# The modulation products c·W moved from VectorE multiply-adds to TensorE column tiles

### Which function is being tuned?

```python
def second_block(x, c, ...):
    c_act = jax.nn.silu(c)
    for layer in range(DEPTH):            # DEPTH = 2
        ...
        x = sandwich(x, c_act, mixer, ..., mod_w[layer, 0], mod_b[layer, 0])
        x = sandwich(x, c_act, mlp, ..., mod_w[layer, 1], mod_b[layer, 1])

def sandwich(x, c_act, sublayer, g_pre, g_post, w_mod, b_mod):
    shift, scale, gate = jnp.split(c_act @ w_mod + b_mod, 3, axis=-1)
    h = rms_norm_2(x, g_pre) * (1 + scale[:, None]) + shift[:, None]
    return x + gate[:, None] * rms_norm_2(sublayer(h), g_post)
```

### What was edited?

The product goes to TensorE. Each block of 128 x 1024 is now the moving operand of four plain fp32 matmuls whose stationary operand is 128 x 32 (the column `c[k]` repeated 32 times, made once at the start as `c_columns`). The four write rows 0-31, 32-63, 64-95 and 96-127 of 256 columns in one of the two banks of `outs`, and eight blocks accumulate there. Then VectorE copies the 128 x 256 result to a tile, TensorE transposes it in two halves, and VectorE picks every 32nd column. The slot of the block is freed by TensorE, with the semaphore `w_read`.

```diff
+        c_wide = sb("c_columns", [P, KD, 32])
...
         def mod_unit(me, l, i, free):
...
-            acc = T2[:, 4 + 2 * (i // KD % 2):6 + 2 * (i // KD % 2), :].rearrange("p t n -> p (t n)")
+            half = (i // KD) % 2
...
-            read = me.tick("dve_step")
-            me.raw_free[s_] = ("dve_step", read)
-            if me.dve:
-                me.dve.wait_ge(w_landed[s_], landed)
+            read = me.tick("w_read")
+            me.raw_free[s_] = ("w_read", read)
+            if me.pe:
+                me.pe.wait_ge(w_landed[s_], landed)
                 if k == 0:
-                    me.dve.wait_ge(sem["dve_step"], free)
-                    me.dve.wait_ge(sem["act_step"], me.c_ready)
-                    me.dve.tensor_scalar(acc, W32[:, s_, :], c_act[:, 0:1], None, ALU.mult).then_inc(sem["dve_step"], 1)
-                else:
-                    me.dve.wait_ge(sem["dve_step"], me.mod_last)
-                    me.dve.scalar_tensor_tensor(acc, W32[:, s_, :], c_act[:, k:k + 1], acc, ALU.mult,
-                                                ALU.add).then_inc(sem["dve_step"], 1)
-            me.mod_last = read
+                    me.pe.wait_ge(sem["dve_step"], free)
+                for j in range(4):
+                    last = mm(me, O[32 * j:32 * j + 32, half, 0:256], c_wide[:, k, :],
+                              W32[:, s_, 256 * j:256 * j + 256], k == 0, k == KD - 1)
+                last.then_inc(sem["w_read"], 1)
             return read
 
         def mod_out(me, l, i, read):
...
-            summed, made = me.tick("pe_step"), me.tick("dve_step")
+            kept, turned, made = me.tick("dve_step"), me.tick("pe_step"), me.tick("dve_step")
+            if me.dve:
+                me.dve.wait_ge(sem["w_read"], read)
+                me.dve.tensor_copy(T[:, 2, 0:256], O[:, half, 0:256]).then_inc(sem["dve_step"], 1)
             if me.pe:
-                me.pe.wait_ge(sem["dve_step"], read)
-                for t in range(8):
-                    last = mm(me, Q[:, 0, t:t + 1], acc[:, t * P:(t + 1) * P], M["ones"][:, 0:1])
+                me.pe.wait_ge(sem["dve_step"], kept)
+                for h in range(2):
+                    last = me.pe.transpose(Q[:, 0, h * P:(h + 1) * P], T[:, 2, h * P:(h + 1) * P], M["ident"])
                 last.then_inc(sem["pe_step"], 1)
             if me.dve:
-                me.dve.wait_ge(sem["pe_step"], summed)
-                me.dve.tensor_copy(MD[:, n:n + 8], Q[:, 0, 0:8]).then_inc(sem["dve_step"], 1)
+                me.dve.wait_ge(sem["pe_step"], turned)
+                me.dve.tensor_copy(MD[:, n:n + 8].rearrange("p (j h) -> p h j", h=2),
+                                   Q[:, 0, 0:256].rearrange("p (h c) -> p h c", h=2)[:, :, 0:P:32]
+                                   ).then_inc(sem["dve_step"], 1)
             return made
...
-            me.c_ready = me.tick("act_step")
+            silu, wide = me.tick("act_step"), me.tick("dve_step")
             if me.act:
                 me.act.wait_ge(sem["c_landed"], 32)
                 me.act.activation(c_act, c_act, ACT.Silu).then_inc(sem["act_step"], 1)
+            if me.dve:
+                me.dve.wait_ge(sem["c_landed"], 32)
+                me.dve.wait_ge(sem["act_step"], silu)
+                me.dve.tensor_copy(c_wide[:], c_act.unsqueeze(2).broadcast_to([P, KD, 32])).then_inc(sem["dve_step"], 1)
```

More of the change, by code:

```diff
@@ L430, in mod_out @@
             half, n = (i // KD) % 2, 48 * l + 8 * (i // KD)
-            acc = T2[:, 4 + 2 * half:6 + 2 * half, :].rearrange("p t n -> p (t n)")
-            summed, made = me.tick("pe_step"), me.tick("dve_step")
+            kept, turned, made = me.tick("dve_step"), me.tick("pe_step"), me.tick("dve_step")
+            if me.dve:
+                me.dve.wait_ge(sem["w_read"], read)
+                me.dve.tensor_copy(T[:, 2, 0:256], O[:, half, 0:256]).then_inc(sem["dve_step"], 1)
             if me.pe:
-                me.pe.wait_ge(sem["dve_step"], read)
-                for t in range(8):
-                    last = mm(me, Q[:, 0, t:t + 1], acc[:, t * P:(t + 1) * P], M["ones"][:, 0:1])
+                me.pe.wait_ge(sem["dve_step"], kept)
+                for h in range(2):
+                    last = me.pe.transpose(Q[:, 0, h * P:(h + 1) * P], T[:, 2, h * P:(h + 1) * P], M["ident"])
                 last.then_inc(sem["pe_step"], 1)
             if me.dve:
-                me.dve.wait_ge(sem["pe_step"], summed)
-                me.dve.tensor_copy(MD[:, n:n + 8], Q[:, 0, 0:8]).then_inc(sem["dve_step"], 1)
+                me.dve.wait_ge(sem["pe_step"], turned)
+                me.dve.tensor_copy(MD[:, n:n + 8].rearrange("p (j h) -> p h j", h=2),
+                                   Q[:, 0, 0:256].rearrange("p (h c) -> p h c", h=2)[:, :, 0:P:32]
+                                   ).then_inc(sem["dve_step"], 1)
             return made
```

### What does the profiler show before the change?

One profiled execution on the slowest core, in us unless ns is written; L12 is line 12 of the kernel. 1 busy time (PEld: TensorE's weight loads), 2 busy tenths in 40 slices (PEclk: granted clock), 3 DMA queues, 4 the chain that ended last, 5 costly groups with the idle time before them and its releaser, 6 DMA issues.

```text
span 4055.7 us, 44073 instructions
## 1 busy us (share of the span) xinstructions
PE 3671.5 (91%) x17621; PEld 2812.2 (69%) x17621; DVE 1733.3 (43%) x2395; ACT 1002.4 (25%) x1943; POOL 1899.6 (47%) x1218
## 2 busy tenths in 40 slices
PE   7899887999989998879999799998899889979998
PEld 5677675777666776657776576775688667657875
DVE  3454423867135553247672444223633143225341
ACT  1244213212033331232111444332201023212010
POOL 3343552666533435526665243433466533335663
PEclk8999999999989999999999799999899989989999
DMA  4112221555311213215552122221233222122332
GB/s 124 56 58 58 88 79 47 178 174 164 88 57 53 64 51 90 80 54 171 166 164 76 42 70 61 70 55 52 83 99 92 77 66 58 47 68 78 94 91 60
DMA packets 578690, 345.14 MB, mean 85 GB/s; under 512 B 15935, under 2 KB 561976, under 8 KB 578488
## 3 DMA queue, kind: packets, MB, share of 16 engines
q1 hardware_dynamic: 574541, 337.34, 28.8%
q10 hardware_dynamic: 3947, 4.99, 0.4%
HBM read 340.14 MB, written 2.14 MB: 84 GB/s over the span
## 4 chain that ended last, share of the span: by engine, by line
PE 77%; DVE 9%; ACT 6%; POOL 3%; issue 2%; DMA 2%; SPq 0%; ACTq 0%; DVEq 0%; POOLq 0%
PE gemm L215 20%; PE gemm L217 19%; PE gemm L216 19%; PE outs L296 7%; PE scores L296 5%; POOL w_low L202 2%; DMA w_raw<-in_f_w_up 2%; PE gemm L252 1%; PE scores L1403 1%; PE gemm L253 1%; PE gemm L254 1%; POOL w_high L200 1%; DVE work L423 1%; DVE work L1392 1%; ACT tiles L592 1%
## 5 line engine op out<-in xcount | busy, mean ns | idle before, releaser
L200 POOL CAST w_high<-w_raw 128x1024 fp32r<-128x1024 f32 (+3 forms) x585 | 571.8, 977 | 2034.5 <-PE gemm L217 1586.9
L202 POOL TENSOR_TENSOR w_low<-w_raw,w_high 128x1024 fp32r<-128x1024 f32 (+3 forms) x585 | 1254.2, 2144 | 46.8
L215 PE MATMUL gemm<-x_high,w_high 128*128 128x512 f32 x2584 | 1048.3, 406 | 73.9 <-POOL w_low L202 56.4
L216 PE MATMUL gemm<-x_low,w_high 128*128 128x512 f32 x2584 | 1022.7, 396 | 0.0
L217 PE MATMUL gemm<-x_high,w_low 128*128 128x512 f32 x2584 | 1021.7, 395 | 0.0
L215 PEld LDWEIGHTS gemm<-x_high,w_high 128*128 128x128 f32 x2584 | 495.3, 192 | 210.4 <-POOL w_low L202 70.9
L215 PE MATMUL gemm<-split_tiles,w_high 128*128 128x512 f32 (+1 forms) x1456 | 577.4, 397 | 27.8 <-DVE split_tiles L529 9.5
L217 PEld LDWEIGHTS gemm<-x_high,w_low 128*128 128x128 f32 x2584 | 493.9, 191 | 108.4 <-issue 0.8
L216 PEld LDWEIGHTS gemm<-x_low,w_high 128*128 128x128 f32 x2584 | 494.8, 191 | 102.6 <-issue 4.0
L216 PE MATMUL gemm<-split_tiles,w_high 128*128 128x512 f32 (+1 forms) x1456 | 564.7, 388 | 0.0
L217 PE MATMUL gemm<-split_tiles,w_low 128*128 128x512 f32 (+1 forms) x1456 | 564.3, 388 | 0.0
(11 more groups left out here) (342 smaller groups left out, 3707.3 us busy)
## 6 DMA issues: line engine op xcount, KB each, us to landing
w_raw<-in_mod_w SPq DMA_DIRECT2D x96, 512.0 KB, 3.7
w_raw<-in_mlp_w SPq DMA_DIRECT2D x96, 512.0 KB, 4.0
w_raw<-in_w_in SPq DMA_DIRECT2D x88, 512.0 KB, 3.8
w_raw<-in_f_w_up SPq DMA_DIRECT2D x88, 512.0 KB, 4.9
w_raw<-in_e_w_in SPq DMA_DIRECT2D x48, 512.0 KB, 3.9
w_raw<-in_o_w_in SPq DMA_DIRECT2D x30, 512.0 KB, 3.9
w_raw<-in_w_branch SPq DMA_DIRECT2D x48, 256.0 KB, 2.7
w_raw<-in_mlp_w SPq DMA_DIRECT2D x32, 384.0 KB, 3.4
```

Of the source, the lines that this page charges most:

```text
L200: me.pool.tensor_copy(WH[:, h, 0:n], W32[:, s, 0:n]).then_inc(sem["pool_done"], 1)
L202: me.pool.tensor_tensor(WL[:, h, 0:n], W32[:, s, 0:n], WH[:, h, 0:n].bitcast(F32), ALU.subtract).then_inc(sem["w_split"], 1)
L215: me.pe.matmul(o, wh, hi, start=begin and k == 0, stop=False)
L216: me.pe.matmul(o, wh, lo, start=False, stop=False)
```

### How fast was the old version?

| | |
|---|---|
| time, median of 3 | 4062.52 us (4057.59 to 4062.63) |
| profiled execution: time, span | 4057.59 us, 4055.7 us |
| granted TensorE clock, mean | 0.957 |
| PE busy | 3671.5 us (91%) |
| DVE busy | 1733.3 us (43%) |
| POOL busy | 1899.6 us (47%) |
| ACT busy | 1002.4 us (25%) |
| multiply-adds of mod_w (L423) | 177.4 us, 84 instructions |

### What was predicted before the run?

TensorE was taken to set the pace while the modulation weights are multiplied. Blocks +46, sums -22, copy and transposes +11 and waits -15 made +20 us, 4082 us, with a range of 4058 to 4108 us.

### Did it help?

New time over old: 1.0062, so slower.

The changed kernel took 4087.85 us (median of 6, 4080.68 to 4095.93) against 4062.57 us before: ratio 1.0062, 95% interval 1.0047 to 1.0079. That is 25 us slower, where +20 us was forecast.

A forecast was written before the change was run, and what follows sets the result against it.

The forecast's parts named there:

- TensorE sets the pace; VectorE's 177 us of multiply-adds bring back only what TensorE waits for: Modulation-weight stretches of both layers: TensorE is the bound, and VectorE's 177.4 us in 84 instructions run beside it.
- The four column groups run side by side: Four 32-column matmuls of each block on TensorE overlap; if they did not, the kernel would take about 4200 us.
- A block costs 0.48 us, 46 us in all: TensorE's added narrow matmuls: 0.48 us for each of 96 units with the stagger, +46 us.
- the streaming of 256 columns (0.43 us): In each block on TensorE: two fp32 records of one group, 0.21 us for 256 elements, together about 0.43 us.
- a stagger: Offset between the four column groups of a block, included in the 0.48 us taken for a unit.
- 15 us of waits come back: TensorE's first matmul of a unit waits 26 us in all over both layers' modulation stretches; 15 us were expected back.
- the start of the stage: Some of the 26 us of TensorE's waits belongs to it, so only 15 us were expected back.
- They come from weight slots freed late, a bank freed late and a slowed GpSimd: The three ways VectorE's multiply-adds were said to make TensorE wait in the modulation stretches; 15 us expected back.
- The sums go (-22 us), a copy and two transposes come (+11 us): TensorE loses twelve partition sums of 1.84 us each; a copy, its handshake and two transposes cost about 0.9 us each time.
- VectorE would be ready for the copy at once: At the copy of the accumulated result, VectorE should have finished the gated tile, so the copy starts at once.
- The sum: Whole kernel: 46 - 22 + 11 - 15 = +20 us, giving 4082 us.

### Why was the prediction right on the outcome, and which steps of it missed?

**The outcome.** The change made the kernel 25 us slower (4087.85 against 4062.57 us, ratio 1.0062, 1.0047 to 1.0079); +20 us and a range of 4058 to 4108 us had been forecast. The main cause: TensorE was the bound in this stretch, and it got 96 blocks of work at 0.80 us each, 77 us, while it lost only sums of 22 us and waits of some 34 us. The 0.80 us is read from the trace, where a unit with its block takes 6.24 us instead of 5.44 us, and from runs of the changed kernel: with half the columns it took 4069.17 us and 0.59 us a block, with one matmul of 8 columns 4052.29 us and 0.39 us a block.

**TensorE sets the pace; VectorE's 177 us of multiply-adds bring back only what TensorE waits for.** Right. VectorE's busy time fell by 195 us and the kernel became slower.

**The four column groups run side by side.** Right. With only two of the four groups the changed kernel took 4088.95 us, and four records filled 0.62 us where eight fill 0.64 us. The Trainium skill has this in "TensorEngine Tiling (Array Packing)", section "Key Properties": different tiles can execute in parallel. The trace agrees, by those two numbers.

**A block costs 0.48 us, 46 us in all.** Here the step failed: it priced the streaming of 256 columns (0.43 us) and a stagger, and not what a small group of fp32 matmuls between large ones costs whatever it streams. The streaming was right, 0.21 us for each 128 columns; a fixed 0.39 us comes on top, found even with one narrow matmul of 8 columns. Missed by 31 us. Most of it was to be seen in the kernel before: between large matmuls its sums, fp32 matmuls of one column at the full width, take 0.21 us each, and the second large matmul behind them starts 0.32 us after the first, where 0.23 us is the normal step; that makes about 0.3 us for a single one (an estimate from these rows). What the narrow width adds is on the way in: the first narrow matmul starts 0.32 us behind the last large one and its weight load stands idle 0.35 us, while the sums, and the full-width transposes in the kernel after, start at the normal 0.23 us. The Trainium skill says in the same section, "Key Properties" of "TensorEngine Tiling (Array Packing)", that changing the tiling mode drains TensorE. The trace fits, with 0.09 us a block (0.32 less 0.23), not with the whole 0.39 us. The 0.41 us for which the first large weight load behind the block stands idle shrinks with the columns, to 0.20 us with 128 and to nothing with 8, and is no part of the fixed cost. No run tried the product with full-width weights, so this division of the 0.39 us is read from traces and not shown by an experiment.

**15 us of waits come back.** This step failed too, in the other direction. The kernel before, with the 96 loads left out and the multiply-adds at full size on a constant tile, took 4030.88 us against 4064.44 us: 34 us of waits. The forecast counted 26 us of TensorE's waits for GpSimd's split and for a gemm bank, and took 11 us off for the start of the stage. Both steps were too low. Its second stretch began too late: with 1820 to 2130 us in place of 1845 to 2115 us the count is 30.1 us. And nearly all of it went, to 4.9 us in the changed kernel and 4.8 us in the one without the loads. These rows show 25 of the 34 us. The rest is not isolated: the modelled end of a matmul can cover the start of a gap (in 700 to 1045 us the weight loads show 17.6 us of waits where the matmuls show 12.8 us), and in 715 to 725 us, where TensorE waited 3.0 us, the granted clock was 0.83 in the kernel before and 1.00 after.

**They come from weight slots freed late, a bank freed late and a slowed GpSimd.** The first was right, and it is the cause of nearly all. With the loads and the full multiply-adds in place, but each slot freed by one narrow matmul of TensorE, GpSimd's wait for the unit's weights fell from 63.0 to 4.1 us and TensorE's for the split from 12.8 to 3.6 us, and the kernel took 4068.35 us: 37.5 us above the run without loads, which is what 96 narrow matmuls at 0.39 us cost. The waits for a gemm bank (1.4 and 3.4 us) were gone as well, and VectorE still did 81.4 us of multiply-adds beside GpSimd in 700 to 1045 us, so a slowed GpSimd did not cost much by itself. Cutting the multiply-adds from 1024 columns to 8, on the other hand, gave back only 10.6 us: they still took half their time (1013 ns each instead of 2080 ns), still stood in VectorE's program order behind the convolution, and held the slot until then. How much of the 34 us an instruction of no length at all would give back was not tried.

**The sums go (-22 us), a copy and two transposes come (+11 us).** Right but for size, the second term being 6 us and not 11: with the transposes a unit takes 0.2 to 0.3 us more than its neighbours, and TensorE waited 1.7 and 1.6 us for the copy in the two stretches, about 6 us in all. That VectorE would be ready for the copy at once held for most of the twelve, but TensorE waited three times. The 22 us of the sums are read from the trace; no run took them out alone.

**The sum.** 77 - 22 + 6 - 34 = +27 us against the 25 us measured. That the forecast of +20 us came so close is luck: its two large errors, 31 us too little for the blocks and 19 us too little for the waits, had opposite signs.

### What carries over to other kernels?

Where a ring of buffers is loaded in order, ask which engine frees a slot and what stands in front of it in that engine's program. Here an engine that is not the bound held back the bound one by 34 us through a late release. VectorE's busy share of 43% over the whole span hid it: in 700 to 1000 us of the kernel before, where the waits lie, it was busy 66 to 82% of the time, so that work queued behind other work. Cutting the work to 8 columns gave back 10.6 us; moving the release gave back the waits. Small matmuls put into the stream of a bound TensorE must be priced with a fixed cost beside their columns: at 0.39 us a time, doing two blocks behind every second unit would save at most about 19 us by this account (not tried). Two terms of the forecast were wrong and cancelled in the sum, so check terms one by one against the trace, by the period of a unit, before trusting a total.

### What did the runs show of the hardware?

- One 32-wide fp32 matmul of 8 columns between 128-wide matmuls of 512 columns cost 0.39 us of TensorE's time (a unit took 5.83 us instead of 5.44 us). The step into the narrow width was 0.32 us where a full-width fp32 matmul started after 0.23 us.
- A third and fourth 32-column group beside two cost 0.02 us (eight records in 0.64 us, four in 0.62 us).
- A VectorE multiply-add of 8 columns took 0.21 us alone and 2.14 us when it started beside GpSimd's subtraction of 1024 columns; it ended at 774.25 us and the subtraction at 774.23 us. The Trainium skill says in "GPSIMD Engine Reference", section "Key points", that the two engines share their SBUF interfaces, with contention for VectorE instructions with two SBUF inputs. The trace agrees, with these numbers.
